# Hybrid decoder layer on eight cores: operator evictions at the end of ScalarE's step, and retention's tables, zeros and a wait moved across a block seam

## The diff under test

Four things. (1) In ACT's step the two operator evictions move from the start to the end. (2) The five tables of retention are loaded by SP inside block 1: four at step 10, gnw at step 19 after the last use of cst_t, which lies at the same place. (3) The zeros of qm and mhalf are written by POOL in block 1, after the D diagonals. (4) SP's waits for the last u and for the tables and D leave the end of block 1 and stand in block 2 after tile_in(1), ahead of operators(0). To make room, buffers of block 1 move to other addresses; no shape changes.

```
-        uring = [at(base + 65536 + 6144 * i, ...
-        Cop2 = at(base + 77824, ...     (Kop2, Bp, pr, E8c, E8s, Et, bst_t, DDf, DD8 likewise)
+        uring = [at(base + 144384 + 6144 * i, ...
+        Cop2 = at(base + 70656, ...
@@ block 1, sync
+                    if t == 10:
+                        for dst, src in ((mask_t, mask), (kdec_t, kdec), (qdec_t, qdec), (rowm_t, rowm)):
+                            sp.dma_start(out=dst[:], in_=src).then_inc(s_tab, 16)
+                    if t == 19:
+                        sp.wait_ge(s_Cop, 8)
+                        sp.dma_start(out=gnw_t[:], in_=gnw).then_inc(s_tab, 16)
...
-                    sp.wait_ge(s_usp[i], 48)
                 for i in range(6):
                     sp.wait_ge(s_hst[i], 16 * (3 if i < 5 else 2))
-                sp.wait_ge(s_esp, 48)
@@ block 1, gpsimd, behind the D diagonals
+                g.memset(qm[:], 0.0).then_inc(g_qm, 1)
+                g.memset(mhalf[:], -0.5).then_inc(g_qm, 1)
                 g.wait_ge(s_dd, 6)
+                g.wait_ge(g_qm, 2)
                 g.wait_ge(n1["hb"], NT)
                 load_kv(g, 0)
@@ block 1, scalar
                 for t in range(22):
+                    if t < NT:
+                        a.wait_ge(s_xa[t % 2], 16 * (t // 2 + 1))
+                        norm_act_head(a, t, xa[t % 2][:], hb[t % 2][:], n1)
+                    if 0 < t <= NT:
+                        turned_out(t - 1)
+                    u_out(t - 1)
                     if t - 2 in W_AT:
...
-                    if t < NT:
-                        a.wait_ge(s_xa[t % 2], 16 * (t // 2 + 1))
-                        norm_act_head(a, t, xa[t % 2][:], hb[t % 2][:], n1)
-                    if 0 < t <= NT:
-                        turned_out(t - 1)
-                    u_out(t - 1)
@@ block 2, sync
                 tile_in(0)
-                for dst, src in ((mask_t, mask), (kdec_t, kdec), (qdec_t, qdec), (rowm_t, rowm), (gnw_t, gnw)):
-                    sp.dma_start(out=dst[:], in_=src).then_inc(s_tab, 16)
                 tile_in(1)
+                sp.wait_ge(s_usp[0], 48)
+                sp.wait_ge(s_usp[1], 48)
+                sp.wait_ge(s_esp, 48)
                 operators(0)
@@ block 2, gpsimd
                 load_qg(g, 0)
-                g.memset(qm[:], 0.0).then_inc(g_qm, 1)
-                g.memset(mhalf[:], -0.5).then_inc(g_qm, 1)
-                g.wait_ge(g_qm, 2)
                 g.wait_ge(s_tab, 80)
```

More of the change, by code:

```diff
@@ L285, in build @@
         xa = [at(base + 49152 + 8192 * i, "xa%d" % i, [128, D]) for i in range(2)]
[L286 to L296, removed]
+        uring = [at(base + 144384 + 6144 * i, "uring%d" % i, [128, 8, 384], BF16) for i in range(2)]
+        Cop2 = at(base + 70656, "Cring", [128, 2, 4, 9, 2, 32], BF16)
+        Kop2 = at(base + 79872, "Kring", [128, 2, 8, 128], BF16)
+        Bp = at(base + 83968, "Bp", [128, 8, 2, 4, 32], BF16)
+        pr = [at(base + 100352 + 2304 * i, "pr%d" % i, [128, 4, 9, 16]) for i in range(4)]
+        E8c = at(base + 109568, "E8c", [128, 32, TC])
+        E8s = at(base + 117760, "E8s", [128, 32, TC])
+        Et = at(base + 125952, "Et", [128, 32, TC // 2])
+        bst_t = at(base + 130048, "bst_t", [128, 32, 2, 16])
+        DDf = at(base + 134144, "DDf", [128, 8, 128])
+        DD8 = at(base + 138240, "DD8", [128, 8, 3, 128], BF16)
         hb = [at(mix_base + 4096 * i, "hb%d" % i, [128, D], BF16) for i in range(2)]
```

## The program it belongs to

```
h    = rms_norm(x, norm_mix)
u, q, k, v, g = split(h @ w_in)
lam_bar = exp(lam * dt);  b_bar = ((lam_bar - 1) / lam) * b
xs[n] = lam_bar * xs[n-1] + b_bar u[n];   y = Re(c xs) + d * u     (S5)
o = retention_chunked(rotary(q), rotary(k), v);  group norm, silu(g) gate
```

## Baseline

| | us |
|---|---|
| median of 3 runs | 2230.89 |
| the profiled execution, its own time | 2227.82 |
| its span, slowest core (3) | 2226.3 |
| spans of the 8 cores | 2214.3 to 2226.3 |
| PE busy in the span | 1932.3 (87%) |
| block 1, to the first instruction of block 2 | 0 to 348.6 |
| mean granted TensorE clock of core 3 | 0.942 |

### Profiler output for the unedited kernel

The page is one execution under the profiler, slowest core; times in us unless marked ns, Lnnn a source line. Parts: engine busy times, 40 slices in busy tenths (PEclk is TensorE's granted clock), DMA queues, the critical chain, the costliest instruction groups (busy, mean ns, idle before and its releaser), DMA issues.

```text
span 2226.3 us, 34663 instructions; the slowest of 8 cores (2214.3 to 2226.3 us)
## 1 busy us (share of the span) xinstructions
PE 1932.3 (87%) x12584; PEld 1062.0 (48%) x12584; DVE 897.5 (40%) x1821; ACT 478.6 (21%) x1085; POOL 277.5 (12%) x292
## 2 busy tenths in 40 slices
PE   0555574898988988979999999999999999999997
PEld 0333352444445444434455466456556546645653
DVE  7444462667666665643152410311221141132027
ACT  3333331242341441432041000000000000000014
POOL 5000001122121121121101011011001101100100
PEclk9877786998998998989999999999999999999999
DMA  9544469726846654508846497186538709636804
GB/s 193 155 140 134 140 159 227 179 97 144 217 105 188 142 142 147 157 22 193 193 45 95 55 117 76 20 114 63 51 53 100 71 6 129 61 38 91 80 1 170
DMA packets 316629, 251.02 MB, mean 113 GB/s; under 512 B 204592, under 2 KB 276144, under 8 KB 312752
## 3 DMA queue, kind: packets, MB, share of 16 engines
q0 software_dynamic: 242176, 100.67, 38.3%
q1 hardware_dynamic: 74288, 148.14, 20.8%
HBM read 303.28 MB, written 46.17 MB: 157 GB/s over the span
## 4 chain that ended last, share of the span: by engine, by line
PE 52%; DMA 1%; ACT 0%; issue 0%; DVE 0%; DVEq 0%; ACTq 0%; SPq 0%
PE ps L1546 31%; PE ps L1559 15%; PE ps L1523 5%; DMA xn<-xs 1%; PE ps L339 0%; DVE actT L1600 0%; ACT sil L1641 0%; ACT sqs L1648 0%; DVEq L1473 0%; ACT mixT L371 0%; DVE xn L1569 0%; ACT small L1655 0%; DVE small L1614 0%; DVE small L1617 0%; DVEq L1599 0%
## 5 line engine op out<-in xcount | busy, mean ns | idle before, releaser
L1546 PE MATMUL ps<-mixT,wgu 128*128 128x384 bf16 x4224 | 687.7, 326 | 1.5 <-ACT mixT L371 1.3
L1546 PEld LDWEIGHTS ps<-mixT,wgu 128*128 128x128 bf16 x4224 | 413.1, 98 | 275.1 <-issue 1.8
L1559 PE MATMUL ps<-w,actT 128*128 128x512 bf16 x1584 | 342.8, 379 | 9.2 <-DVE actT L1600 9.2
L1600 DVE TENSOR_TENSOR actT<-sil,ps 128x384 bf16<-128x384 f32 x132 | 73.2, 554 | 610.4 <-ACT sil L1641 610.4
L934 PE MATMUL ps<-wkv,hTc 128*128 128x512 bf16 x1088 | 266.2, 402 | 24.5 <-POOL mhalf L864 21.6
L1569 DVE TENSOR_TENSOR xn<-xn,ps 128x512 f32<-128x512 f32 x252 | 171.3, 687 | 261.0 <-PE ps L1559 176.4
L1641 ACT ACTIVATE sil<-ps 128x384 f32<-128x384 f32 x132 | 64.9, 492 | 900.8 <-PE ps L1546 900.8
L1559 PEld LDWEIGHTS ps<-w,actT 128*128 128x128 bf16 x1584 | 154.5, 98 | 196.9 <-issue 11.4
L934 PEld LDWEIGHTS ps<-wkv,hTc 128*128 128x128 bf16 x1088 | 108.0, 103 | 159.1 <-issue 56.1
L1503 POOL DMA_DIRECT2D wgu<-w_f x88 | 100.4, 1147 | 619.6 <-PE ps L1546 556.0
L465 PE MATMUL ps<-ident,hb 128*128 128x128 bf16 x272 | 31.7, 308 | 151.3 <-DVE hb L351 150.0
(11 more groups left out here) (209 smaller groups left out, 1646.1 us busy)
## 6 DMA issues: line engine op xcount, KB each, us to landing
wgu<-w_f POOLq DMA_DIRECT2D x88, 512.0 KB, 8.5
hTc<-hT_d SPq DMA_DIRECT2D x68, 512.0 KB, 4.2
w<-w_f POOLq DMA_DIRECT2D x11, 2048.0 KB, 17.0
xa<-xs SPq DMA_DIRECT2D x17, 1024.0 KB, 7.0
xn<-xs SPq DMA_DIRECT2D x3, 3072.0 KB, 34.9
y<-yo SPq DMA_DIRECT2D x18, 512.0 KB, 2.7
hT_d<-ring SPq DMA_DIRECT2D x17, 512.0 KB, 7.8
wkv<-w_in POOLq DMA_DIRECT2D x8, 1024.0 KB, 17.4
```

Source lines behind the costliest of these rows:

```text
L1546: ins = pe.matmul(ps[pb + x][:, 0:cn], wgu[fc % 3][:, k, x, :], h2T[:, k, c0:c0 + cn], start=(k == 0), stop=(k == 15))
L1559: ins = pe.matmul(ps[4 + cb][:], actT[k][:, ri * 128:(ri + 1) * 128], w2[:, k, cb * 512:(cb + 1) * 512], start=(k == 0), stop=(k == G - 1))
L1600: v.tensor_tensor(out=actT[fi][:, c0:c0 + cn], in0=sil[n % 2][:], in1=ps[(n % 2) * 2 + 1][:, 0:cn], op=ALU.mult).then_inc(s_act, 1)
```

## On the chip

The kernel now needs 5.5% less time.

The changed kernel takes 2107.62 us (median of 4 runs, 2106.15 to 2110.2) against 2231.01: a ratio of 0.9449, 95% interval [0.9433, 0.9466]. That is 123.4 us less; 114.3 were forecast. The forecast was 2116.6 us, and 2107.6 lies in its range of 2102 to 2146. Some executions of every kernel have a lower granted clock on one die and take longer; the times and ratios here are of the others. The profiled execution has a span of 2104.6 us on its slowest core, 6.

A forecast was written before the change was run, and what follows sets the result against it. Block 1 was taken as bound by a serial loop of PE and ACT; 7.0 us at step 4, 100.3 in twelve steps and 7 at the seam sum to 114.3, giving 2116.6 us, range 2102 to 2146.

The forecast's parts named there:

- The reading of the bound: Block 1: PE waits for DVE's hb, 150.0 us, and ACT for PE's transposes, 81.6 us, forming one serial loop.
- The size of a step: Block 1, twelve steps between the turns of steps 4 and 16: 18.16 us falls to 9.8 each, 100.3 us gained.
- PE's own work: Block 1, PE without idle: turn, projections and W or K sum to 9.2 us a step, taken as the floor.
- the 0.6 us for imperfect interleaving: Block 1 step: an estimate added to PE's 9.2 us, as four resources within 20% of each other don't interleave perfectly.
- Step 4: Block 1, the first step with an eviction: hb is ready sooner, gaining 7.0 us, bounds 5 and 7.
- The clock: PE in block 1: gaps of about a microsecond should keep the upper level; the clock staying low had chance 0.06.
- the tail's row: Tail of block 1 before the change: after 1.51 us idle, 16 matmuls take 2.76 us, too fast for 1.2 GHz.
- The loads of x: Block 1, two buffers: 6.8 us to landing gives 6.3 us a step; not the bound until landing takes 12.7 us.
- Rival 1: Block 1: loads of x become the bound, 18 us to landing, 11.9 us a step, 2142 us; chance 0.18.
- The tables and zeros of parts 2 and 3: Block 1: SP's table issues and POOL's zeros are hidden in waits; cost 0, at most 2 and 7 us.
- The seam: Between blocks 1 and 2: the barrier opens 7.3 us earlier, state_in gains 7 us, bounds 4.9 and 9.1.
- What is late next: At the seam, the forecast named uT again, with a DMA wait of about 9 us left.

The follow-up runs named there:

- e1_order: The kernel before with only ACT's evictions of W and K moved to the end of its step; ratio 0.9450 to the kernel before.
- e6_dve: The changed kernel with DVE leaving out W's products for seven of the eight operators; ratio 0.9418 to the kernel before, step 8.71 us.
- e7_pe: The changed kernel with each projection of u summing 14 of its 16 slices; 2113 us, ratio 0.9440 to the kernel before, step 8.87 us.
- e8_dma: The changed kernel with an unused 0.5 MB copy added in every step from 4 to 16; ratio about 0.958 to the kernel before, step 11.07 us.
- e4_zeros: The changed kernel with the zeros of qm and mhalf back in block 2; ratio 0.9435 to the kernel before.
- e5_tables: The changed kernel with the five tables loaded in block 2 again, between tile_in(0) and tile_in(1); ratio 0.9451 to the kernel before.
- e3_wait: The changed kernel with SP's waits for the last u, tables of turns and D back at the end of block 1; ratio 0.9442 to the kernel before.
- e11_wqg: The changed kernel with the first weights of q and g loaded only when kv_proj(0) is done; ratio 0.9435 to the kernel before.
- e9_pool: The changed kernel with the tables of turns computed by GpSimd beside the steps instead of VectorE; 2126 us, ratio 0.9510 to the kernel before.

## Afterwards

### Why the prediction was right, and where it missed

- **The reading of the bound held.** The serial loop of PE and ACT was what set the step: e1_order alone has the gain, and block 1 from the turn of step 4 to that of step 16 went from 217.9 to 106.0 us.
- **The size of a step was the term that missed**: 9.8 us forecast, 8.83 measured, 112.0 us of gain instead of 100.3. Of these 11.7 us a part was lost behind state_in (below), so that the whole missed by 9.1. The term has two pieces. PE's own work was put at 9.2 and is 8.54 (102.5 us busy in 12 steps): I took 2.76 us for 16 matmuls from a row of a lone group, while 48 in a row take 7.96, 2.65 for 16; likewise a turn starts 0.89 us behind the start of 16 transposes that have 1.06. And the 0.6 us for imperfect interleaving was too much: DVE's 8.7 was forecast and the step is 8.83. My choice of PE as binding was wrong as well; it is DVE, with PE right behind (e6_dve and e7_pe).
- **Step 4**: 7.0 forecast, 6.8 measured (82.27 to 75.43).
- **The clock**: as the tail's row said, short idles kept the upper level, 1.00 in the windows. The margin is small: e7_pe fell to the lower level behind an idle of 2.65 us. The warning of the Trainium skill that frequent short idles make the gate oscillate (TensorE: Matmul & The Clock Gate, A second HAM failure mode: psum-queue depth-cycling) is borne out by e7_pe's idles of 2.0 to 2.6 us (granted clock 0.95 on core 3), not by the changed kernel's of about 1 us.
- **The loads of x**: 84% of DMA forecast, 0.93 seen, because the step was shorter; landing 9.5 us, inside the 12.7. Rival 1 was the nearest danger, and e8_dma shows its sum right.
- **The tables and zeros of parts 2 and 3** cost nothing in block 1, as forecast: e4_zeros and e5_tables have the same step.
- **The seam: right in sum at state_in, wrong in its steps, so the sum was partly luck.** 7 us forecast, 6.7 measured between the two slowest cores, 5.9 in the medians. But kv_proj(0), forecast near 7 us earlier, came 0.5 us earlier: hTc(0) and cs_t, 4.3 and 5.1 us to landing before, now took 9.6 and 12.0, beside 2 MB of tables of turns and the weights of q and g. I had counted the barrier and not who shares the DMA engines behind it; where the tables of turns have landed first (e3_wait) or the weights come later (e11_wqg), kv_proj(0) is 1 to 2 us earlier. uT was to be issued 4.9 us earlier and was 3.0: I took 7.8 us for the landing of the store that operators(0) wait for, as before, and it took 10.4, against 7.7 with the waits undone. Of its wait, 9 us were to be left and 3.1 were. What moved state_in is mostly the 0.75 MB of tables that no longer travel then (e5_tables): uT lands in 3.7 us less.
- **The 7 us did not stay.** I wrote that all behind state_in keeps its length. Step 4, the twelve steps and state_in together are 125.5 us earlier on the slowest cores, but the span is 121.7 us shorter. The tile loads take some back: PE's waits for them between 60 and 120 us behind the last turn rise from 4.8 to 7.1 us (medians), and at the first transpose of q 4.3 us are left. In the time of the whole kernel the seam can't be told from nothing: e1_order has 0.9450 without it and the changed kernel 0.9438 and 0.9449 with it.
- **What is late next**: in block 1 the last weights of u, on some cores in some executions, by 1.6 to 17.9 us (e1_order, e3_wait, e7_pe, e9_pool, e11_wqg). I had not listed it: I looked at what follows each wait removed, not at the loads that a doubled pace reaches sooner.

What stays open: where exactly the last 2 to 3 us of e11_wqg go behind the first transpose of q, as they are below the spread of the cores; why wblk lands late on some cores only; and what the late weights and the lower clock each cost e7_pe.

### What to carry to other kernels

Where two engines wait for each other once per step, look for work of the next step that stands behind the wait only by its place in the queue; putting it ahead can be worth the whole serial part, here half of each step. Before trusting the new pace, add up every engine and the DMA share per step: the sums of VectorE and TensorE were within 5% of the step measured here, and with the DMA share at 0.93 the list also said that one more load can't pay. It did not show that VectorE slows beside GpSimd; that took a run. At this seam, where the DMA engines are full, moving a wait or the zeros gained nothing; moving bytes away did, and even that was partly given back.

### What the runs showed of the hardware

- VectorE beside a busy GpSimd: a 64x512 product 1491 ns instead of 686, though the two work on different tiles, and 687 again once GpSimd is done (e9_pool).
- TensorE's clock after short idles: 2.32 and 2.71 us kept the upper level, 2.65 us on the same core did not. With an idle of 2.0 to 2.6 us in every third step the granted clock of a core was 0.95 over the steps (e7_pe, core 3); with 1.14 us or less it was 1.00 (changed kernel).
- With 0.5 MB more to move in each step, beside some 2.5, the DMA queue went from 92.1% to 98.7% busy, and the time to landing of a 1 MB load from 9.5 to 17.0 us (e8_dma).
- The last 1 MB store of block 1 landed in 7.7 us when nothing was issued until it had landed (e3_wait, core 1), and in 10.4 us beside the tile loads and weights that the changed kernel issues next (core 6).
